# FFN weight casts written as separate DRAM rows, and decay-row transfers issued by SyncE

## The edit

The cast's source and destination are written as rows of 2048 elements, the even rows first and then the odd ones; the same elements are moved. Stream E leaves GpSimd and goes to SyncE, and the x loads, which stood ahead of everything on SyncE, become a stream N of SyncE, so that both follow the table of times.

```diff
+    "sp": {},                       # in GLAGS
...
-    def sp_norm(e, N):
-        for ti in range(N.ntiles):
-            rows = rows_of(ti)
-            if ti >= 3:
-                e.wait_ge(n_dve, N.tag, "xs", ti - 3)
-            e.dma(N.xb[ti % 3][0:rows, :], N.rows(ti)).then_inc(*n_ld[ti % 3].up(N.tag, ti))
+    def norm_load(e, N, ti):
+        rows = rows_of(ti)
+        e.dma(N.xb[ti % 3][0:rows, :], N.rows(ti)).then_inc(*n_ld[ti % 3].up(N.tag, ti))
...
+    def rows4k(t, n):
+        return AP(t.tensor, t.offset, [[2048, 2], [4096, n // 2], [1, 2048]])
...
-                e.dma(w_ffn_in_h[k], w_ffn_in[k]).then_inc(*c_in.up(k))
-                e.dma(w_ffn_out_h[k], w_ffn_out[128 * k:128 * k + 128, :]).then_inc(*c_out.up(k))
+                e.dma(rows4k(w_ffn_in_h[k], 128), rows4k(w_ffn_in[k], 128)).then_inc(*c_in.up(k))
+                e.dma(rows4k(w_ffn_out_h[k], 64), rows4k(w_ffn_out[128 * k:128 * k + 128, :], 64)).then_inc(*c_out.up(k))
...
-        gdn_all(e, "pool", {"L": st_l, "R": st_r, "G": st_g, "A": st_a, "P": st_p, "E": st_e})
+        gdn_all(e, "pool", {"L": st_l, "R": st_r, "G": st_g, "A": st_a, "P": st_p})
...
     def sp_gdn(e):
+        def st_n(ti):
+            if ti == 0:
+                for t0 in range(3):
+                    norm_load(e, NX, t0)
+            yield
+            yield
+            if ti + 3 < NX.ntiles:
+                e.wait_ge(n_dve, NX.tag, "xs", ti)
+                norm_load(e, NX, ti + 3)
+            yield
+            yield
+            yield
+
+        def st_e(j):                 # as it stood in pool_gdn
+            (tok0, W, TT, cs, is_s) = GW[j]
+            e.wait_ge(g_dve, "GT", j)
+            e.dma(decay_h[j, :, 0:W], GT[:, 0:W]).then_inc(*g_dro.up(j))
+            yield
+            e.wait_ge(g_dro, j)
+            if j > 0:
+                e.wait_ge(g_pool, "qh", j - 1)
+                e.wait_ge(g_dve, "eGl", j - 1)
+            e.dma(eGbc[:, :, 0:W], AP(decay_h.tensor, decay_h[j].offset, [[0, 128], [256, 4], [1, W]])).then_inc(*g_dri.up(j))
+            yield
+
+        gdn_all(e, "sp", {"N": st_n, "E": st_e})
...
     def sp_program(e):
-        sp_norm(e, NX)
         sp_gdn(e)
```

More of the change, by code:

```diff
@@ L1428, in pool_gdn @@
         pool_masks(e)
[L1429 to L1439, removed]
         def st_g(j):
```

## The computation

```python
xn = rmsnorm(x, g_pre_mix)
# gated DeltaNet branch, chunked
glog = -exp(a_log) * softplus(gdn_a + dt_bias)
G = cumsum(glog, axis=-1)                    # per chunk and head
L = exp(where(tri, G[..., :, None] - G[..., None, :], -inf))
o = einsum('bhtd,bhdv->bhtv', qc * exp(G)[..., None], S) + ...
...
h = x + rmsnorm(merged @ w_out, g_post_mix)
gate, up = split(rmsnorm(h, g_pre_ffn) @ w_ffn_in, 2)
y = h + rmsnorm((silu(gate) * up) @ w_ffn_out, g_post_ffn)
```

## The kernel as it stood

| quantity | value |
|---|---|
| time, median of 3 runs | 1638.97 us |
| lowest and highest run | 1634.86 and 1846.45 us |
| the profiled execution's own time | 1636.47 us |
| its span, slowest core | 1634.6 us |
| spans of the eight cores | 1614.0 to 1634.6 us |
| mean granted clock of the cores | 0.934 to 0.939 |
| TensorE, VectorE, ScalarE, GpSimd busy | 87%, 48%, 43%, 34% |
| chain that ended last: TensorE, DMA | 71%, 4% |
| packets of GpSimd's queue, of SyncE's queue | 31296, 13456 |
| cast of one w_ffn_in block, issue to landing (median) | 15.2 us |
| cast of one w_ffn_out block | 16.2 us |
| casts of w_ffn_in issued, first and last | 139.3 and 358.7 us |
| first FFN load of a cast block issued | 1077.1 us |
| write of decay_h, issue to landing (median of eight) | 1.6 us |

### One profiled run, no edit

How to read it: one execution, slowest core, us unless ns; L and a number is a source line. 1 busy time by engine, 2 the same in 40 slices (tenths; PEclk the granted TensorE clock), 3 DMA queues, 4 the chain that set the end, 5 groups by cost and what they waited for, 6 DMA issues and landing times.

```text
span 1634.6 us, 29672 instructions; the slowest of 8 cores (1614.0 to 1634.6 us)
## 1 busy us (share of the span) xinstructions
PE 1426.9 (87%) x12327; PEld 879.4 (54%) x12438; DVE 786.4 (48%) x1248; ACT 695.3 (43%) x1344; POOL 548.1 (34%) x582
## 2 busy tenths in 40 slices
PE   3678888887569888888699999999999999999996
PEld 2467767666447667666444444445444444444542
DVE  4676666556427778565622222248532332323421
ACT  2786666566535556666522222256212112112221
POOL 4434555544424233212133333357322112112102
PEclk9789999898779878998699999999999999999998
DMA  8426656541776343423651111033751432423311
GB/s 178 111 85 80 102 87 88 76 67 28 134 145 166 93 117 117 78 40 66 109 111 32 27 27 27 14 114 112 245 194 72 149 114 100 150 98 109 137 52 46
DMA packets 44886, 159.21 MB, mean 97 GB/s; under 512 B 6444, under 2 KB 7696, under 8 KB 43664
## 3 DMA queue, kind: packets, MB, share of 16 engines
q0 software_dynamic: 31296, 110.49, 32.2%
q1 hardware_dynamic: 13456, 46.82, 8.3%
HBM read 191.34 MB, written 36.36 MB: 139 GB/s over the span
## 4 chain that ended last, share of the span: by engine, by line
PE 71%; DVE 10%; ACT 9%; DMA 4%; issue 3%; POOL 2%; POOLq 0%; DVEq 0%; ACTq 0%; SPq 0%
PE psum L106 69%; PE psum L111 2%; ACT L116 2%; ACT glnv L116 1%; DMA wkv<-w_mem_kv 1%; DMA wfi<-w_ffn_in_h 1%; DVE hS L121 1%; ACT mP L116 1%; DVE hth L158 1%; ACT hln L116 1%; ACT gth L116 1%; DVE xs L127 1%; DVE gGT L158 1%; DMA new_gdn_p<-gS 0%; DMA decay_h<-gGT 0%
## 5 line engine op out<-in xcount | busy, mean ns | idle before, releaser
L106 PE MATMUL psum<-hnT,wfi 128*128 128x512 bf16 (+1 forms) x1727 | 313.6, 341 | 5.0 <-DMA wfi<-w_ffn_in_h 3.4
L106 PEld LDWEIGHTS psum<-hnT,wfi 128*128 128x128 bf16 x1760 | 147.8, 98 | 169.2 <-DMA wfi<-w_ffn_in_h 4.2
L106 PE MATMUL psum<-xnT,wgate 128*128 128x512 bf16 (+1 forms) x937 | 190.2, 345 | 1.2
L116 ACT ACTIVATE fth<-psum 128x512 f32<-128x512 f32 x110 | 57.5, 523 | 235.3 <-PE psum L106 229.2
L116 ACT ACTIVATE mgth<-psum 128x512 f32<-128x512 f32 (+1 forms) x120 | 62.0, 522 | 197.7 <-DVE mgterm L133 116.5
L133 DVE SCALAR_TENSOR_TENSOR fs<-fth,psum 128x512 f32<-128x512 f32 x110 | 65.4, 594 | 143.4 <-ACT fth L116 142.6
L106 PEld LDWEIGHTS psum<-xnT,wgate 128*128 128x128 bf16 x960 | 83.2, 99 | 93.3 <-issue 3.6
L106 PE MATMUL psum<-wfoa,actT 128*128 128x512 bf16 (+1 forms) x566 | 129.7, 379 | 0.6
L101 POOL DMA_DIRECT2D wfi<-w_ffn_in_h x88 | 47.1, 536 | 234.4 <-PE psum L106 230.4
L106 PE MATMUL psum<-xnT,whg 128*128 128x256 bf16 (+1 forms) x864 | 101.3, 277 | 0.0
L133 DVE SCALAR_TENSOR_TENSOR mgterm<-mgth,psum 128x512 f32<-128x512 f32 (+1 forms) x80 | 47.5, 594 | 110.8 <-PE psum L106 94.4
(11 more groups left out here) (333 smaller groups left out, 2762.6 us busy)
## 6 DMA issues: line engine op xcount, KB each, us to landing
wfi<-w_ffn_in_h POOLq DMA_DIRECT2D x88, 512.0 KB, 3.6
w_ffn_in_h<-w_ffn_in POOLq DMA_DIRECT2D x22, 512.0 KB, 15.2
xt<-x_prompt SPq DMA_DIRECT2D x16, 512.0 KB, 4.5
oxt<-x_prompt SPq DMA_DIRECT2D x16, 512.0 KB, 3.9
y_prompt<-fyt SPq DMA_DIRECT2D x16, 512.0 KB, 2.6
wgate<-w_in_gates POOLq DMA_DIRECT2D x8, 768.0 KB, 7.1
w_ffn_out_h<-w_ffn_out POOLq DMA_DIRECT2D x22, 256.0 KB, 16.2
wfoa<-w_ffn_out_h POOLq DMA_DIRECT2D x17, 256.0 KB, 3.8
```

The lines of the kernel that those rows point to most:

```text
L106: return self.go(self.h.matmul(out, lhsT=lhsT, rhs=rhs, start=start, stop=stop))
L116: return self.go(self.h.activation(out=out, in_=in_, func=func, **kw))
```

## Measured

The edit cost 1.1% of the run time.

| quantity | before | changed |
|---|---|---|
| median time | 1637.26 us | 1655.4 us |
| ratio to before, 95% interval | | 1.0113 [1.009, 1.0136] |
| spans of the eight cores | 1614.0 to 1634.6 us | 1644.0 to 1653.7 us |

The medians are those of the runs made side by side; each kernel had one run in a slower state of the chip (1846.45 and 1737.84 us), which the ratio leaves out. The changed kernel is 18 us slower, and every one of its eight cores has a longer span than any core had before. From the page of the changed kernel: span, busy time, packets, queues, and the transfers of part 6.

What follows compares the result with a forecast made beforehand. It took waits ending TensorE's idle time in the first 435 us as the bound. Decay rows 3 us, GpSimd's other waits 1 and shorter rows 1 made 5 us off 1639: about 1634 us, 8 in 10 between 1616 and 1646.

Steps and rivals of the forecast that it cites:

- TensorE computes in a fixed order: First 435 us: TensorE computes 32 to 38 of 43 to 47 us in fixed order; only waits ending its idle time count.
- even casts twice as long stay hidden: Twenty-two cast pairs start between 139 and 359 us, are read only from 1077 us on; doubled length stays hidden.
- shorter rows let the decay transfers in sooner: While casts run, DMA engines busy 0.6 of the time: decay and x transfers get in sooner, worth 1 us.
- the decay rows issued by SyncE take 5 us off the first window: decay_h write falls from 7.78 to 2 to 3 us; 3 of 5 us kept, 1 us more from GpSimd's other waits.
- The way to slower that was named: SyncE issues x tiles late, two more us in each of 14 TensorE waits: 1662 us; slower by over 2%, chance 0.04.

## Looking back

### Why the prediction was wrong

Forecast were 1634 us and a range of 1616 to 1646 us; measured were 1655.4 us, 18 us above the kernel before, where 5 us below had been forecast.

The main cause is one halt of GpSimd. With the casts as 128 and 64 rows, GpSimd cannot issue its 21st cast until what it has in flight is nearly through; that takes 22.9 to 24.2 us on the eight cores, and the state update that stands behind the casts in its order holds up VectorE, ScalarE and TensorE. The same casts with the groups moved, so that the 21st and the 41st open a group, took 1635.98 us, 19.4 us less than the changed kernel, with not one packet less. That is shown. It takes both parts of the change: neither the row-wise casts alone nor the decay rows' move alone brought a halt. With the decay rows on SyncE the sum of the casts' rows decided the place every time: 20 casts of mixed size and 15 casts of w_ffn_in alone both are 1920 rows, and both end in the halt; rows four times as long made none. With the decay rows in GpSimd's queue this rule was not borne out (see what is open, below).

Point by point:

- That TensorE computes in a fixed order, so that only a wait that ends its idle time counts: right, and the lost time is such a wait, 19.2 us of TensorE on VectorE, with the end on GpSimd.
- That even casts twice as long stay hidden, as they are only read from 1077 us on, and so cost nothing: this step failed. It asked when the casts' data are needed, and not what it costs the engine to issue them. The casts did land in time, with medians of 15.7 and 23.0 us against 15.2 and 16.2. The cost came from the issuing side: 0.8 to 0.9 us instead of 0.5 for a w_ffn_in cast, and the halt.
- That shorter rows let the decay transfers in sooner, worth 1 us: the wrong way round. In the changed kernel VectorE waited 13.3 us in all for the decay rows' landing on the slowest core; with the decay rows on SyncE and whole-block casts it waited 3.2 us there, and before the change 2.3 us. In the kernel with the groups moved it waited 5.4 us on the slowest core, and its total was 0.9996 of before, so there this cost did not show.
- That the decay rows issued by SyncE take 5 us off the first window, of which 3 stay, and 1 us more elsewhere: the size was too large. The write of the first decay row took 3.9 to 5.0 us on the eight cores of the changed kernel instead of the 2 to 3 us forecast. GpSimd's addition to gD, the first window's landmark, came 2.7 us sooner on core 0 of the changed kernel, 0.4 us sooner with the decay rows moved alone, and 0.6 us later in the kernel with the groups moved. With the decay rows moved alone the kernel took 1636.46 us, 0.9995 of before, with an interval from 0.9974 to 1.0017. So a gain cannot be told from zero, though the 4 us forecast for this part are just inside the interval.
- The way to slower that was named, x tiles issued late by SyncE, did not come: TensorE waited 28.7 us in all for the normed x tiles, where it waited 28.5 us before.

The two parts also act on each other. With the casts alone as rows, the decay rows still in GpSimd's queue, the kernel took 1664.3 us, 1.5% more than before, with no halt: the 4 KB write took 11 us behind the casts, and GpSimd waited 62.4 us for such writes in all. Moving the decay rows to SyncE as well takes this loss of about 26 us away and brings the halt in its place, so 9 us are won and 18 us stay lost.

This agrees with the Trainium skill, "DMA: Bandwidth & Descriptors", section "SWDGE vs HWDGE vs iDMA", by which the queue of GpSimd and that of SyncE are different ones within each DMA engine, and the engine goes round between them: with row-wise casts running, the write took 3.7 to 3.9 us from SyncE's queue, and 11 us behind the casts of GpSimd's own (core 0 of each kernel).

Open is why no halt was seen with the casts alone, where the decay rows add to the same queue. Packets do not explain it. GpSimd's queue had moved 18848 packets at the changed kernel's halt, 19247 where only w_ffn_in was cast as rows, and in both the next cast makes 1040 more. With the casts alone it had moved 16592 ahead of the 17th cast, and at 1040 and 528 packets a cast it passes those sums ahead of the 20th or the 21st, in the middle of a group, and GpSimd did not pause. If the decay rows count for more than their packets, the sum may have been reached where nothing was in flight; that was not tried. What is being filled, no trace here names.

### What to carry to other kernels

A transfer that nobody waits for is not free: ask also what its issue does to the engine that issues it, and what stands behind it in that engine's order. These runs suggest: when GpSimd shows a long pause ahead of a transfer with no semaphore to end it, count the rows issued so far, make the rows longer, or put the place where the sum is reached at the start of a group, when little is in flight. And a small transfer on which a chain hangs does not belong in the queue of large ones.

### What the runs showed of the hardware

- With the decay rows in SyncE's queue, GpSimd halts in issuing after a certain sum of rows if transfers are in flight, and goes on when they are about done: 22.9 to 24.2 us with four casts of the group issued, 25.5 to 28.4 us with six, of which three were row-wise. The sum came again after 20 more casts, 1920 rows. With little in flight no pause was seen. With the decay rows in GpSimd's own queue no halt was seen at all.
- A cast from DRAM to DRAM written as rows makes seven packets of under 512 B for each row. With the decay rows moved alone the page counts 6740 such packets; 4224 rows brought 36308, which is 7 x 4224 more, and 1056 rows brought 14132, 7 x 1056 more. Whole blocks do not show them. With the row's own packet a row is eight packets.
- The Trainium skill has the store that GpSimd writes descriptors to as rings in SBUF ("DMA: Bandwidth & Descriptors", "SWDGE vs HWDGE vs iDMA"), one for reads and one for writes, each spread over 16 partitions, with 16 KiB set aside in each ("SBUF — State Buffer", "SBUF size: 192, 224, or 256?"). At the 16 B of a descriptor in the first page's "Terms" that would be 1024 descriptors in a partition, an estimate from these pages; ten pairs of casts at eight packets a row are 10 x 192 x 8 / 16 = 960 for each DMA engine, near to it. But the trace has 18848 packets of this queue ahead of the first halt, 1178 for each engine, so the estimate alone does not give the place. No run here shows the ring itself.
